# Two MLP weight maps asked for after the transposes of the gated h, and the first keys' weights after the third input tile

## The diff under test

Two places of GpSimd's program, which here only issues transfers. The first keys' weights (`weights(0)`) are asked for when the third input tile is in rather than at once, and the queries' weights (`weights(1)`) come right behind them rather than after the fourth tile. The maps of slices 1 and 2 wait, beside the last `wo` chains, for all 16 transposes.

```diff
             pool.dma_start(out=ident_b, in_=ident_d).then_inc(ident_in, 16)
+            pool.wait_ge(x_in[2], 16)
             weights(0)
-            pool.wait_ge(x_in[3], 16)
             weights(1)
             zero_rows(2)
...
                 elif fg < 3:
                     full(pool, ("wo", 15, 0))
                     full(pool, ("wo", 15, 1))
+                    for q in range(4):
+                        pool.wait_ge(mt_in[q], 16 * 4)
                 elif fg < 7:
```

## What the kernel has to compute

```python
u = _rmsnorm(h, norm_mix_g[l])
z = jnp.einsum('bsd,dn->bsn', u, w_in[l])
q, k, v, pz, ga, gp = jnp.split(z, offs, axis=-1)
a = _attention_branch(q, k, v).astype(dt)        # three groups of heads, dilation 1, 4, 16
p = _pool_branch(pz, w_pool_grp[l], pool_scale[l]).astype(dt)
merged = (jax.nn.sigmoid(ga) * jnp.einsum('bsc,cd->bsd', a, w_att_out[l])
          + jax.nn.sigmoid(gp) * jnp.einsum('bsc,cd->bsd', p, w_pool_out[l]))
h = h + jnp.einsum('bsd,de->bse', merged, w_out[l])
m = _rmsnorm(h, norm_mlp_g[l])
hid = jnp.square(jax.nn.relu(jnp.einsum('bsd,df->bsf', m, w_mlp_in[l])))
h = h + jnp.einsum('bsf,fd->bsd', hid, w_mlp_out[l])
return _rmsnorm(h, norm_final_g)
```

## Baseline

| | |
|---|---|
| time, median of 3 | 1003.57 us |
| profiled execution, its own time | 1002.81 us |
| its span, slowest core (all: 998.3 to 1001.2) | 1001.2 us |
| TensorE busy | 951.9 us, 95% of the span |
| VectorE, ScalarE, GpSimd busy | 595.0, 357.2, 48.8 us |
| DMA | 74.02 MB, 74 GB/s on the mean |
| mean granted TensorE clock | 0.993 |
| maps of slices 1 and 2 asked for | 539.20 to 541.31 us, four of 1 MB |
| SyncE has issued the last transpose | 543.0 us |
| first keys' weights asked for, landed | 2.20 us, 12.0 us later |
| first queries' weights asked for, landed | 17.74 us, 10.8 us later |

### One profiled run, no edit

The page is one execution under the profiler, slowest core; times in us unless marked ns, Lnnn a source line. Parts: engine busy times, 40 slices in busy tenths (PEclk is TensorE's granted clock), DMA queues, the critical chain, the costliest instruction groups (busy, mean ns, idle before and its releaser), DMA issues.

```text
span 1001.2 us, 16326 instructions; the slowest of 8 cores (998.3 to 1001.2 us)
## 1 busy us (share of the span) xinstructions
PE 951.9 (95%) x5402; PEld 504.4 (50%) x5402; DVE 595.0 (59%) x821; ACT 357.2 (36%) x628; POOL 48.8 (5%) x67
## 2 busy tenths in 40 slices
PE   2899999999999999999999599999999999999997
PEld 1457876576775444444444244444444444444443
DVE  3795255687776433344576137566574838475586
ACT  4785277554776222222233131211203030211343
POOL 2211100101000000000000000000000000000000
PEclk9999999999999999999999799999999999999999
DMA  9963321315133930020786700403113040400034
GB/s 236 325 198 64 64 44 23 65 17 55 24 59 51 236 94 5 17 43 1 150 193 103 123 1 1 84 1 51 34 19 66 1 85 1 85 1 1 22 148 168
DMA packets 37679, 74.02 MB, mean 74 GB/s; under 512 B 21984, under 2 KB 21984, under 8 KB 35552
## 3 DMA queue, kind: packets, MB, share of 16 engines
q0 software_dynamic: 10368, 32.08, 19.7%
q1 hardware_dynamic: 27232, 40.90, 13.5%
HBM read 92.47 MB, written 8.39 MB: 101 GB/s over the span
## 4 chain that ended last, share of the span: by engine, by line
PE 87%; DMA 4%; ACT 3%; DVE 2%; issue 2%; SPq 0%; ACTq 0%; DVEq 0%
PE psf L434 64%; PE psf L478 8%; PE psf L482 6%; DMA arena<-arena 3%; PE psf L489 3%; DMA arena<-xh 1%; PE psf L512 1%; PE psf L560 1%; ACT arena L757 1%; PE psf L626 1%; PE psf L554 1%; PE psf L574 1%; PE psf L592 1%; PE psf L609 1%; ACT arena L834 1%
## 5 line engine op out<-in xcount | busy, mean ns | idle before, releaser
L434 PE MATMUL psf<-arena 128*128 128x512 bf16 x3072 | 665.8, 380 | 11.2 <-DMA arena<-arena 11.2
L434 PEld LDWEIGHTS psf<-arena 128*128 128x128 bf16 x3072 | 300.8, 98 | 374.4 <-issue 14.2
L878 ACT ACTIVATE arena<-psf 128x512 f32<-128x512 f32 x128 | 76.5, 598 | 322.3 <-PE psf L434 322.3
L1068 DVE SCALAR_TENSOR_TENSOR arena<-psf,arena 128x512 f32<-128x512 f32 x224 | 166.9, 750 | 30.3 <-PE psf L434 11.5
L1056 DVE SCALAR_TENSOR_TENSOR arena<-psf,arena 128x512 bf16<-128x512 f32 x128 | 88.6, 692 | 148.7 <-ACT arena L878 148.7
L478 PE MATMUL psf<-arena 128*128 128x512 bf16 (+1 forms) x480 | 113.7, 378 | 1.7 <-DVE arena L926 1.0
L1026 DVE TENSOR_TENSOR arena<-psf,arena 128x512 f32<-128x512 f32 x64 | 44.3, 692 | 96.6 <-PE psf L434 96.6
L863 ACT ACTIVATE arena<-psf 128x512 f32<-128x512 f32 x64 | 38.2, 598 | 118.3 <-PE psf L434 118.3
L834 ACT ACTIVATE arena<-arena 128x512 bf16<-128x512 f32 (+1 forms) x98 | 59.9, 619 | 29.4 <-DVE arena L988 18.9
L478 PEld LDWEIGHTS psf<-arena 128*128 128x128 bf16 x480 | 45.2, 98 | 45.5 <-issue 4.1
L482 PE MATMUL psf<-arena 128*128 128x256 bf16 x552 | 65.9, 273 | 0.0
(11 more groups left out here) (69 smaller groups left out, 473.4 us busy)
## 6 DMA issues: line engine op xcount, KB each, us to landing
arena<-xh SPq DMA_DIRECT2D x48, 512.0 KB, 11.8
arena<-w_m POOLq DMA_DIRECT2D x16, 1024.0 KB, 13.0
arena<-w_in POOLq DMA_DIRECT2D x20, 512.0 KB, 9.3
y<-arena SPq DMA_DIRECT2D x16, 512.0 KB, 2.8
arena<-w_out POOLq DMA_DIRECT2D x1, 2048.0 KB, 17.8
arena<-btab SPq DMA_DIRECT2D x3, 512.0 KB, 3.7
arena<-w_po POOLq DMA_DIRECT2D x4, 384.0 KB, 5.3
arena<-gmix_b SPq DMA_DIRECT2D x1, 512.0 KB, 11.1
```

The lines of the kernel that those rows point to most:

```text
L434: inst = pe.matmul(o, lhsT=l, rhs=r, start=i == 0, stop=i == len(pairs) - 1)
L878: act.activation(out=rtmp[no % 2], in_=w512(ps), func=AF.Relu).then_inc(relu_done, 1)
L1068: dve.scalar_tensor_tensor(out=hbuf[s][:, hs], in0=w512(full(dve, key)), scalar=r2[:, s:s + 1], in1=hbuf[s][:, hs], op0=ALU.mult, op1=ALU. ...
```

## Forecast, written ahead of the run

The prediction took TensorE to bound the kernel. From 1003.57 us before, it took off 11.2 us for the hole and 1.8 us for the slow clock, 13.0 us, with 0 for the start: 990.5 us, range 988.3 to 993.5.

## Measured

The kernel now needs 1.4% less time.

The time is 988.86 us (median of 4 runs, 988.57 to 989.37), against 1003.57 us before (median of 3, 1003.3 to 1003.8). In some single runs the cores of one die had a lower granted clock and the kernel took 18 us longer or more; such runs, one of the kernel before here, are left out of every median and mean of this document. The ratio is 0.9856, 95% interval 0.9843 to 0.9868: 14.5 us less. The profiled execution took 988.74 us with a span of 987.1 us on its slowest core, 14.1 less than the 1001.2 us of before.

A forecast was written before the change was run, and what follows sets the result against it.

The forecast's parts named there:

- The hole goes, 11.2 us: In hid 0 of the MLP, TensorE's idle stretch before the last quarter, waiting for transposes, was to vanish: 11.2 us gained.
- The slow clock behind it goes, 1.8 us: After the idle stretch in hid 0, 12 matmuls were to take 2.6 rather than 4.4 us: 1.8 us gained.
- The maps do not come late: Hid 1's map, asked for at 546 and landing 10.4 us later, was to be there at 556.5, needed at 566.7.
- The MLP in sum, 13.0 us: In the MLP, 11.2 us of idle TensorE and 1.8 us of slow clock were to go, 13.0 us together.
- The start, 0: At the kernel's start, third tile perhaps 2 us earlier, keys' weights at 24.2; counted 0, between 1 us gained and 2 lost.
- What would have made it slower: In the MLP, transposes slow by themselves, ending at 570.6, first map at 581: about 1008 us; chance of slower 0.04.

## Looking back

### Why the prediction was right

The forecast was 990.5 us with a range of 988.3 to 993.5, and the time came out at 988.86 us. The main cause of the 14.5 us is one transpose. The last of the 16 transposing DMAs that bring the MLP's input into mT, 128 tokens each, took 29.3 us instead of 3.1, because 4 MB of MLP maps (the weights of its next two slices) were asked for just ahead of it. TensorE stood 11.2 us for it and then ran on at half clock for 3.9 us. With the maps asked for behind it, it takes 3.1 us and neither is left. With only the maps' wait for the transposes the kernel took 989.95 us, against 1003.40 for the kernel before beside it.

- **The hole goes, 11.2 us.** Right: 54 matmuls run in the 11.21 us where there was 1. Over the cores of the profiled execution before the hole was 9.2 to 11.2 us, and longest on the slowest, which sets the time.
- **The slow clock behind it goes, 1.8 us.** Right, slightly low: 22 matmuls instead of 12 run in the 4.41 us behind it, 10 more at 0.20 us, 2.0 us. The granted clock there was 0.55 of 2.4 GHz, up to 574.5 us at the lower level of 1.2 GHz, to which it had fallen while TensorE stood, and is 1.00 now, after a stretch with no gap.
- **The maps do not come late.** Right: the first, which the second slice (hid 1) needs, was asked for at 543.75 and took 11.0 us, so it was in at 554.8, for a chain that starts near 566. The transposes were all in at 543.7, not 546.
- **The MLP in sum, 13.0 us.** Right within 0.4 us. On the slowest core the time from a chain near 89 us to the end of mo 0 (the first slice's second product) went from 545.9 to 532.5 us, 13.4 us; on the mean of the cores 12.5 us.
- **The start, 0.** Mis-sized, and the step of the forecast that missed, though 0.7 us lies between its 1 gained and 2 lost. The forecast put the third tile 2 us sooner and the keys' weights at 24.2 us, just when their chain used to start. The third tile came 3.25 us sooner, at 12.11 us, so the weights were asked for at 12.5 and the chain began at 23.09. It then does wait 3.35 us for them, and yet starts 0.95 us sooner than at 24.04. Of that, 0.7 us lasts: the chain near 89 us went from 89.49 to 88.80 on the slowest core, and on the mean of the eight cores it starts at 88.23 in the two kernels that ask for the keys' weights late and at 88.93 in the four that do not. With the keys' weights at once and only the queries' weights sooner nothing of it was there, 89.07 us against 88.19. With the start changed alone the mean span of the cores went from 999.9 to 999.0 us over all runs.
- **What would have made it slower**, that the transposes are slow by themselves and end at 570.6 all the same, did not happen.

What the forecast had only as "put into the same engines" is more exact in the traces. Once the transpose is under way, the DMA engines move as many packets of one as of the other: 94 and 94 in 5 us, 114 and 113 in the next 5, and still 4 and 3, 6 and 5, 5 and 6, 5 and 4 in the quarters of the one us from 552. So they take them in turn. The Trainium skill, "DMA: Bandwidth & Descriptors", section "Queues, rings and completion order", states that an engine goes round its queues and changes at packet boundaries. The traces agree that the queues take turns. For a packet the page gives some 9 to 17 descriptors as typical; the turns here are of single packets as the trace counts them, and whether such a packet holds one descriptor or several is not shown.

The last transpose moves 1056 packets, nearly all of 256 B, and the four maps 576, 512 of them of 8 KB. So one for one the transpose could not end before the maps did: 655 of its packets moved only from 565 to 570 us, as the maps ran out. With the maps still asked for without a wait, but in packets of 2 KB, the counts were 400 and 399, and the last transpose took 19.6 us. TensorE then waited 1.4 us instead of 11.2 on the slowest core, and the kernel took 993.80 us, 991.57 in the profiled execution. The smaller transfers were also asked for over 8.5 us rather than 2.1, but maps were moving beside the transpose until it ended, and its own first packets came no sooner. So the hole came of the size of the packets beside the transpose, and not of the 4 MB as such.

The measured gain is 14.7 us between the medians (14.5 by the ratio); this account, 13.4 and 0.7, and the spans of the profiled executions come to 14.1. The rest is in the executions that were profiled: that of the kernel before, 1002.81 us, lay 0.8 us below its median, that of the full change 0.1.

### What to carry to other kernels

A short transfer with small packets, here a transposing DMA of 256 B packets, can be held up by large packets of another queue (29.3 us instead of 3.1). Look in the trace for one issue whose landing takes many times the median of its line, and see whether TensorE waits for it. Ask for bulk that has slack behind it, if the slack is longer than its transfer (here the first map was needed 22 us after it was asked for, and landed after 11). Where the bulk cannot wait, try it in smaller packets: here that brought 10.6 of the 12.5 us that the MLP gained on the mean of the cores. In a loading phase, try what is needed first at the head, even if a weight then comes after its consumer is ready (here 3.35 us after, with 0.7 us gained all the same).

### What the runs showed of the hardware

- Two DMA queues with work at the same time share by packets, not by bytes (94 and 94 packets in 5 us, 400 and 399 with smaller ones): 256 B packets beside 8 KB packets had 3.6% of the engines' time, beside 2 KB packets 15.5%. With 2 KB packets the maps moved 0.72 MB in 5 us against 0.76 MB with 8 KB, so the smaller packets cost the bulk some 5% of its rate there, with the transpose moving 0.10 MB instead of 0.02.
- With maps in flight, the last transpose moved its first packets only some 5 us after its issue (nothing from 541 to 545 us, 1 packet from 545 to 546, 5 in the next us and 25 from 547 to 548; SyncE began to issue it at 540.92). Without them they moved some 1 us after (issued from 540.16, 2 packets by 541.3 and 555 from 541 to 542). The wait did not shrink with 2 KB packets (issued from 541.43, the first after 546). The reason is open.
